# A down matrix in two freed rooms, weighted one-hots turned by TensorE, and p scaled by two engines

## The chip, the cores and the metric

The kernel runs on one core of one Trainium2 chip. The metric is the device time of one execution in microseconds (us). A core has five engines that run their own instruction lists side by side and wait for one another through semaphores: TensorE (PE, with its weight loads as PEld), VectorE (DVE), ScalarE (ACT), GpSimd (POOL) and SyncE (SP), which here issues nearly all transfers from HBM.

## What is computed

One decoder layer on 256 tokens of width 1024, in float32: two kinds of attention side by side (8 heads each), an output projection, and a mixture of experts in which each token goes to two of 32 experts.

```python
p = jax.nn.softmax(s, axis=-1)              # 16 heads, causal, 256 x 256
o = jnp.einsum('bhqk,bkhd->bqhd', p, v)
...
x = x + concat(rms_norm(o_a), rms_norm(o_b)) @ w_out
h = rms_norm(x)
g_sel = top_1(h @ w_router_group)           # 1 of 4 groups
e_top = top_2(expert logits in that group)  # 2 of its 8 experts
for each of the 32 experts:                 # HIDDEN = 256
    y = (silu(xb @ w_gate[e]) * (xb @ w_up[e])) @ w_down[e]
x = x + scatter_add(weight * y)
```

Each expert has 1 MB of gate, 1 MB of up and 1 MB of down weights; all 96 MB are read once.

## The kernel before

Tokens lie in two tiles of 128 (t = 0, 1), tokens on the partitions. After the input projections and the head norms comes the attention loop, `for j in range(PAIRS + 2)`, on all engines at once: pair j is heads 2j and 2j + 1. TensorE makes the scores (`scores`), VectorE masks them and takes the maximum (`mask_max`, L1430 to L1432, the maximum times the scale being a two-column operation at L1432), ScalarE the exponential with its row sum (`exponential`, L713), VectorE the reciprocal of the sums (`inverse`, L1446), POOL scales p by it (`normalise`, L560: 128x128 for tile 0 and 128x256 for tile 1), TensorE turns p in three 128x128 pieces (`turn`, L976), VectorE and ScalarE copy the turned p out (`head_pT`, L359), TensorE multiplies with the values (`values`, L992), VectorE scales that (`mixed`, L1441). In iterations 6 to 8 and after the loop TensorE also runs the output projection (`project_out`, L1002). VectorE's list in one iteration is: both `mask_max`, in some iterations a copy of turned heads (L341), `inverse(2j)`, `mixed(j-2)`, `inverse(2j+1)`, `head_pT`.

Then comes the router, and the experts in eight batches of four (`batch`), each expert with room for 32 tokens (C = 32). TensorE gathers the tokens of a batch with one-hot matrices (`gather`, L1102) that VectorE makes from each token's two keys (`one_hot`, L1540; in the first batch L1555), and VectorE scales them into `xg` (L1568). Per expert come `up` (gate and up at once, L1159; in the first expert apart, L1138), ScalarE's copy (`u_ready`, L786), `fold` (L1169), silu on ScalarE, the product on VectorE (L1627), `down` (L1186), and copies of its output by VectorE (L1634) and ScalarE. At the end of a batch `scatter` (L1197) adds the weighted outputs back with a matrix `back` (slots on the partitions, tokens along the row). VectorE makes `back` in `hot_and_back` from rows of the keys and weights that are the same on every partition (`key_bc`). Those rows are made once, in the first batch, by TensorE (`key_rows`, L1116, one group after each of the first two `up`) and copied by ScalarE into tile 1 of x. For the last batch, which is scattered expert by expert, POOL makes the four matrices `back_quarter` (L613 to L620).

Weights have several homes in SBUF: four slots of a ring and some freed rooms. EARLY_UP and EARLY_DOWN name the home of each of the first 16 experts. SyncE issues the loads in one list: `reload_up(e)` waits until the last user of the home has finished `up` (semaphore up_done counts them), `reload_down(e)` likewise with down_done. From expert 10 on the list goes up 10, down 9, up 11, down 10, and so on; from 20 on each expert takes the home of the one four before it.

```python
EARLY_UP = (2, 3, 0, 1, 4, 5, None, 6, 2, 3, 0, 1, 4, 5, 6, 0)
EARLY_DOWN = (2, 3, 0, 1, 4, 5, None, 2, 3, 0, 1, 4, 5, 2, 3, 0)
...
def reload_up(e):
    sp.wait_ge(s["up_done"], user_before(up_home, e) + 1)
    load_expert(sp, up_home(e // EB, e % EB)[0], e)
```

Of the kernel before, what the change touches and what calls it, by code (L numbers as in the profile page):

```python
# [24 lines left out]
P = 128  # L25
S = 256
NT = S // P
# [53 lines left out]
def layer(nc, a, out):  # L81
    with ExitStack() as ctx:
# [68 lines left out]
        w_r = mk_flat[:, 0:KT * (NG + NE)].rearrange("p (k n) -> p k n", k=KT)  # L151
# [20 lines left out]
        mx = mk_flat[:, 288:320].rearrange("p (h t) -> p h t", t=2)  # L172
        nmx = mk_flat[:, 320:352].rearrange("p (h t) -> p h t", t=2)
# [4 lines left out]
        row_base = mk_flat[:, 352:352 + NB]  # L178
        key_now = mk_flat[:, 360:364].rearrange("p (a t) -> p a t", a=2)
        m01 = mk_flat[:, 424:488].rearrange("p (t n) -> p t n", t=NT)  # L180
        key_w = sb("key_w", [P, 4, NT])
        quarter_col = sb("quarter_col", [P, EB])

        slot_col = sb("slot_col", [P, NB + OVB])
        e_key = mk_flat[:, 488:520]
        e_num, g_num = mk_flat[:, 520:552], mk_flat[:, 552:584].rearrange("p (g e) -> p g e", g=NG)
        totals = mk_flat[:, 584:616]
# [9 lines left out]
        def scratch_of(lo, n):  # L197
# [16 lines left out]
        key_bc = x_flat[:, KT * P:KT * P + 4 * S].rearrange("p (a t n) -> p a t n", a=4, t=NT)  # L214
# [3 lines left out]
        back2 = in_zone(2 * S).rearrange("p (a n) -> p a n", a=2)  # L218
# [7 lines left out]
        quarter_parts = in_zone(2 * S).rearrange("p (a n) -> p a n", a=2)  # L226
# [4 lines left out]
        ov = mk_flat[:, 616:616 + 3 * P]  # L231
# [10 lines left out]
            key_ready keybc_done keybc_ready hot_ready gath_done xg_ready up_done u_ready fold_done sil_ready g_ready  # L242
            down_done y_dve y_act back_ready scat_done weight_ready nb_ready ovk_ready ovt_done ov_ready y_out
            p_ready inverse_ready o_squared sum_done ssq_done raw_evac hot_half back_half y_stored dve_step act_step pool_step
            gate_done dn_second up_second_2 up_second_3 quarter_ready quarter_round y_out_act
# [47 lines left out]
        EARLY_DOWN = (2, 3, 0, 1, 4, 5, None, 2, 3, 0, 1, 4, 5, 2, 3, 0)  # L293
# [71 lines left out]
        def _(sp):  # L365
# [44 lines left out]

            for x, free in ((1, "score_done"), (0, "pv_done")):
# [11 lines left out]

# [20 lines left out]
            reload_down(7)  # L444
# [54 lines left out]
        def _(pool):  # L499
# [83 lines left out]
            for i in range(EB):  # L583
                step(pool.iota(slot_col[C * i:C * i + C, 0:NB], [[EB * KEY, NB]], base=i * KEY,
                               channel_multiplier=1, allow_small_or_imprecise_dtypes=True))
                step(pool.iota(quarter_col[C * i:C * i + C, :], [[KEY, EB]], base=(NE - EB) * KEY,
                               channel_multiplier=1, allow_small_or_imprecise_dtypes=True))
# [21 lines left out]
            pool.wait_ge(s["keybc_ready"], 2)  # L609
            pool.wait_ge(s["down_done"], 3 * EB)  # L610
# [1122 lines left out]
```

## Time and profile before

| | us |
|---|---|
| median of 3 runs | 345.31 (343.98 to 347.42) |
| the profiled execution | 345.25 |
| its span, first to last instruction | 343.4 |
| PE busy in the span | 323.0 (94%) |
| DVE busy | 146.6 (43%) |
| ACT busy | 108.3 (32%) |
| POOL busy | 78.6 (23%) |
| moved by DMA | 117.42 MB, mean 342 GB/s |

The profile page gives busy times as averages over the whole span; stages with different limits are mixed in them. The chain of waits follows the execution back from its last instruction: at each step to what released it. Its share is 64% TensorE and 20% DMA. A matmul's end is modelled, so a busy TensorE is not one at its peak. The granted TensorE clock is 0.988 of full speed on the mean.

### The profile page before, as it was taken

To read this page: it belongs to the slowest core of one execution; us is meant where nothing else is said; L and a number is where in the kernel's file an instruction comes from. 1 tells how busy PE (TensorE), PEld (TensorE's weight loads), DVE (VectorE), ACT (ScalarE), POOL (GpSimd) and SP (SyncE) were. 2 spreads that over 40 slices of the span, in tenths; PEclk is the share of its full clock that TensorE was granted. 3 is DMA by queue.
4 is the path that set the end of the run, shared out by engine and by line. 5 is a ranking of instruction groups with operands and counts; after the bars stand their busy time and mean duration, and the time that the engine had idled before them with its cause. 6 is when DMAs were issued, how large, how long until landed. Compare 5 with 4: busy or idle time off the path is not lost.

```text
span 343.4 us, 6173 instructions
## 1 busy us (share of the span) xinstructions
PE 323.0 (94%) x2282; PEld 184.7 (54%) x2282; DVE 146.6 (43%) x432; ACT 108.3 (32%) x289; POOL 78.6 (23%) x141
## 2 busy tenths in 40 slices
PE   7999999998999999999999999999999699787982
PEld 6444445456754547766557555574564276433441
DVE  1100855968843267516523425236351153231411
ACT  4004437268731116143132231322412121220211
POOL 0060964567873200000000000499000000000000
PEclk9999999999999999999999999999999899989999
DMA  8899930019999946389999999999999999999963
GB/s 296 333 405 414 403 161 2 1 51 422 338 424 389 398 201 245 124 333 422 423 420 425 425 366 423 423 421 420 421 422 417 424 426 413 426 423 412 414 245 130
DMA packets 23021, 117.42 MB, mean 342 GB/s; under 512 B 5712, under 2 KB 6224, under 8 KB 11344
## 3 DMA queue, kind: packets, MB, share of 16 engines
q1 hardware_dynamic: 22416, 116.28, 83.5%
q10 hardware_dynamic: 576, 0.74, 0.6%
q8 instruction: 19, 0.31, 0.4%
q14 instruction: 10, 0.08, 0.1%
HBM read 115.97 MB, written 1.05 MB: 341 GB/s over the span
## 4 chain that ended last, share of the span: by engine, by line
PE 64%; DMA 20%; DVE 6%; SPq 3%; POOL 2%; issue 2%; ACT 2%; DVEq 0%; ACTq 0%; POOLq 0%
DMA ring<-in_w_up 18%; PE bank L1159 12%; PE bank L1002 8%; PE bank L876 7%; PE bank L1102 6%; PE bank L1169 5%; PE bank L1186 5%; PE bank L1197 4%; PE bank L893 3%; SPq L469 3%; PE bank L917 2%; DMA gx<-in_attn_norm_g 1%; PE bank L966 1%; PE bank L1058 1%; PE bank L976 1%
## 5 line engine op out<-in xcount | busy, mean ns | idle before, releaser
L1634 DVE COPY zone<-bank 32x256 f32<-32x256 f32 x56 | 23.3, 416 | 58.8 <-PE bank L1186 58.4
L1159 PE MATMUL bank<-ring,x_sb 128*32 128x512 f32 x320 | 40.8, 629 | 5.5 <-DMA ring<-in_w_up 5.5
L1169 PEld LDWEIGHTS bank<-const,zone 128*128 128x128 f32 x256 | 31.6, 191 | 10.4 <-issue 4.6
L786 ACT COPY zone<-bank 128x512 f32<-128x512 f32 x28 | 16.4, 585 | 56.8 <-PE bank L1159 47.1
L1169 PE MATMUL bank<-const,zone 128*128 128x32 f32 x256 | 32.9, 272 | 0.1
L1102 PE MATMUL bank<-zone,actT 128*128 128x128 f32 x256 | 32.4, 280 | 0.1
L1102 PEld LDWEIGHTS bank<-zone,actT 128*128 128x128 f32 x256 | 29.7, 192 | 3.6 <-issue 2.5
L1002 PE MATMUL bank<-ring,actT 128*128 128x512 f32 x64 | 28.6, 595 | 0.0
L893 PE MATMUL bank<-ring,actT 128*128 128x512 f32 x64 | 28.5, 592 | 0.0
L777 ACT COPY zone<-bank 32x256 f32<-32x256 f32 x56 | 20.4, 365 | 24.7 <-PE bank L1186 24.4
L560 POOL TENSOR_SCALAR zone<-zone,rsum 128x128 f32<-128x128 f32 (+1 forms) x32 | 23.8, 763 | 11.2 <-DVE rsum L1446 11.2
L876 PE MATMUL bank<-ring,actT 128*128 128x416 f32 (+1 forms) x64 | 25.4, 555 | 0.6 <-DVE actT L1352 0.6
L1197 PE MATMUL bank<-zone 128*128 128x512 f32 x56 | 25.9, 605 | 0.0
L1186 PE MATMUL bank<-ring,zone 128*32 128x256 f32 x368 | 25.3, 393 | 0.6 <-DVE zone L1627 0.6
L596 POOL IOTA shared<- 128x224 f32 x1 | 0.8, 803 | 104.5 <-PE bank L1186 104.5
L1186 PEld LDWEIGHTS bank<-ring,zone 128*32 128x32 f32 x368 | 11.8, 114 | 16.5 <-issue 11.0
L795 ACT ACTIVATE zone<-bank 128x64 f32<-128x64 f32 x28 | 6.2, 223 | 42.5 <-PE bank L1169 42.5
L1159 PEld LDWEIGHTS bank<-ring,x_sb 128*32 128x32 f32 x320 | 9.0, 111 | 19.6 <-issue 12.6
L893 PEld LDWEIGHTS bank<-ring,actT 128*128 128x128 f32 x64 | 11.8, 190 | 13.4 <-issue 13.4
L876 PEld LDWEIGHTS bank<-ring,actT 128*128 128x128 f32 x64 | 12.0, 190 | 12.8 <-issue 11.8
L1197 PEld LDWEIGHTS bank<-zone 128*128 128x128 f32 x56 | 10.1, 189 | 15.9 <-issue 10.9
L1002 PEld LDWEIGHTS bank<-ring,actT 128*128 128x128 f32 x64 | 11.7, 190 | 12.6 <-issue 12.4
(233 smaller groups left out, 429.3 us busy)
## 6 DMA issues: line engine op xcount, KB each, us to landing
ring<-in_w_down SPq DMA_DIRECT2D x26, 1024.0 KB, 14.0
ring<-in_w_gate SPq DMA_DIRECT2D x23, 1024.0 KB, 11.8
ring<-in_w_up SPq DMA_DIRECT2D x23, 1024.0 KB, 13.9
ring<-in_w_in SPq DMA_DIRECT2D x8, 512.0 KB, 11.8
ring<-in_w_out SPq DMA_DIRECT2D x2, 2048.0 KB, 19.5
ring<-in_w_in SPq DMA_DIRECT2D x8, 464.0 KB, 8.4
extra<-in_w_gate SPq DMA_DIRECT2D x2, 1024.0 KB, 14.6
extra<-in_w_up SPq DMA_DIRECT2D x2, 1024.0 KB, 15.3
```

Of the source, the lines that this page charges most:

```text
L560: ins = pool.tensor_scalar(ap, ap, rsum[:, t, h:h + 1], None, ALU.mult)
L777: ins = act.copy(y_sb[C * i:C * i + C, 256 * q:256 * q + 256], B[7][C * q:C * q + C, 0:256])
L786: act.copy(u_sb.rearrange("p (g j n) -> p g j n", g=2, j=2), B[5][:, :].rearrange("p (g n j) -> p g j n", g=2, j=2)).then_inc(s["u_ready"], 1)
L876: ins = pe_.matmul(B[4 + 2 * c + t][:, 0:col[c + 1] - col[c]], actT[:, k, t * P:(t + 1) * P], w_in[:, k, col[c]:col[c + 1]], start=(k == 0 ...
L893: ins = pe_.matmul(B[bank][:, :], actT[:, k, t * P:(t + 1) * P], w_in[:, k, col[c]:col[c + 1]], start=(k == 0), stop=(k == KT - 1))
L1002: ins = pe_.matmul(B[bank][:, :], actT[:, k, t * P:(t + 1) * P], w_out[:, k, 512 * hf:512 * hf + 512], start=(k == 4 * g), stop=(k == 4 * ...
L1102: ins = pe_.matmul(B[bank][:, k * P:(k + 1) * P], hn[:, t, 4 * part + k, :], hot[:, t, :], start=(t == 0), stop=(t == NT - 1))
L1159: ins = pe_.matmul(B[5][C * j:C * j + C, :].rearrange("p (g n) -> p g n", g=2), x[:, k, C * i:C * i + C], weights[:, k, :, :], start=(k < ...
L1169: ins = pe_.matmul(B[6][:, C * c:C * c + C], u_sb[:, P * c:P * c + P], const[:, CS:CS + C], start=True, stop=True)
L1186: ins = pe_.matmul(B[7][C * q:C * q + C, 0:256], gT[:, j, :], weights[:, j, 256 * q:256 * q + 256], start=(j == 0), stop=(j == 1), skip_gr ...
L1197: ins = pe_.matmul(acc[t][hf][:, :], back[:, t * P:(t + 1) * P], y_sb[:, 512 * hf:512 * hf + 512], start=False, stop=False, skip_group_che ...
L1634: ins = dve.tensor_copy(y_sb[C * i:C * i + C, 256 * q:256 * q + 256], B[7][C * q:C * q + C, 0:256])
```

## The change

Three things are done together.

1. Expert 7's down matrix gets a home of its own, number 7, in two halves: the room of MoBA's keys (`mk`), free once they are turned, and tile 1 of x, free after the second norm. The first half is issued where the router weights were, the second after x1_rt 2. The router weights go to the rope tables' room instead, after the last mask. Small tables move out of `mk`. The downs from expert 8 on shift by one home; EARLY_UP stays.
2. `key_bc`, `key_rows` and the tables for them are gone. VectorE makes a weighted one-hot for each batch with tokens on the partitions (`weighted_hot`), TensorE turns it (`turn_hot`, two transposes after the first `up` of a batch) and VectorE copies it out as `back` (`back_out`). In the last batch TensorE makes the quarters (`turn_quarters`), and POOL's quarter one-hots are gone.
3. VectorE scales p of tile 0 right behind the reciprocal, POOL only tile 1; `turn` waits for each in turn.

```diff
-        EARLY_DOWN = (2, 3, 0, 1, 4, 5, None, 2, 3, 0, 1, 4, 5, 2, 3, 0)
+        EARLY_DOWN = (2, 3, 0, 1, 4, 5, None, 7, 2, 3, 0, 1, 4, 5, 2, 3)
...
-            return (i + 1) % EB, b - (i == 0)
+            return (i + 1) % EB, b - (i % 3 == 0)
...
+            def load_seventh_down(j):
+                sp.dma_start(seventh_down[j], a["w_down"][0, EB + 3].rearrange("(p j) n -> p j n", j=2)[:, j, :]).then_inc(s["seventh_in"], 16)
...
             sp.wait_ge(s["headT_done"], 4)
-            for dst, src in ((w_r[:, :, 0:NG], a["w_router_group"]), (w_r[:, :, NG:], a["w_router_expert"])):
-                sp.dma_start(dst, src[0].rearrange("(p k) n -> p k n", k=KT)).then_inc(s["wr_in"], 16)
+            load_seventh_down(0)
...
+            sp.wait_ge(s["max_ready"], 2 * H)
+            for dst, src in ((w_r[:, :, 0:NG], a["w_router_group"]), (w_r[:, :, NG:], a["w_router_expert"])):
+                sp.dma_start(dst, src[0].rearrange("(p k) n -> p k n", k=KT)).then_inc(s["wr_in"], 16)
             for x, free in ((1, "score_done"), (0, "pv_done")):
...
             load_expert(sp, 0, 2)
-
+            sp.wait_ge(s["x1_rt"], 2)
+            load_seventh_down(1)
...
             reload_up(9)
-            reload_down(7)
             reload_down(8)
...
             def normalise(h):
                 pool.wait_ge(s["inverse_ready"], h + 1)
-                for t in range(NT):
-                    ap = p_sb[:, h % 4, t * P:(2 * t + 1) * P]
-                    ins = pool.tensor_scalar(ap, ap, rsum[:, t, h:h + 1], None, ALU.mult)
-                ins.then_inc(s["p_ready"], 1)
+                wide = p_sb[:, h % 4, P:3 * P]
+                pool.tensor_scalar(wide, wide, rsum[:, 1, h:h + 1], None, ALU.mult).then_inc(s["p_ready"], 1)
...
             def turn(h):
-                pe_.wait_ge(s["p_ready"], h + 1)
+                pe_.wait_ge(s["p_first"], h + 1)
...
                 for j in range(3):
+                    if j == 1:
+                        pe_.wait_ge(s["p_ready"], h + 1)
...
             def inverse(h):
                 dve.wait_ge(s["exp_done"], h + 1)
                 dve.reciprocal(rsum[:, :, h], rsum[:, :, h]).then_inc(s["inverse_ready"], 1)
+                first = p_sb[:, h % 4, 0:P]
+                dve.wait_ge(s["inverse_ready"], h + 1)
+                dve.tensor_scalar(first, first, rsum[:, 0, h:h + 1], None, ALU.mult).then_inc(s["p_first"], 1)
...
+            def turn_hot(b):
+                pe_.wait_ge(s["hot_w_ready"], b + 1)
+                pe_.wait_ge(s["xg_ready"], 2 * b + 2)
+                for t in range(NT):
+                    ins = pe_.transpose(B[4][:, t * P:(t + 1) * P], hot_w[:, t, :], ident)
+                ins.then_inc(s["hot_w_turned"], 1)
+
+            def turn_quarters(part):
...
+                for w in range(2):
+                    for t in range(NT):
+                        lo = C * (2 * part + w)
+                        for q in range(4):
+                            ins = pe_.matmul(B[4][C * q:C * q + C, w * S + t * P:w * S + (t + 1) * P], hot_w[:, t, lo:lo + C], ident,
+                                             start=True, stop=True, skip_group_check=True)
...
                     up(b, i)
-                    if i < 2 and first:
-                        key_rows(i)
-                    elif i == 0 and gathered:
+                    if i == 0:
+                        turn_hot(b)
+                    if i == 0 and gathered and not first:
                         scatter(b - 1)
...
+            def weighted_hot(b, row, key):
+                for t in range(NT):
+                    dve.tensor_scalar(hot_w[:, t, :], row, key[:, 0, t:t + 1], key_w[:, 2, t:t + 1], ALU.is_equal, ALU.mult)
+                for t in range(NT):
+                    ins = dve.tensor_scalar(hot_part[:, t, :], row, key[:, 1, t:t + 1], key_w[:, 3, t:t + 1], ALU.is_equal, ALU.mult)
+                ins.then_inc(s["hot_w_half"], 1)
+                dve.wait_ge(s["hot_w_half"], b + 1)
+                dve.tensor_tensor(hot_w[:, :, :], hot_w[:, :, :], hot_part[:, :, :], ALU.add).then_inc(s["hot_w_ready"], 1)
...
+            def back_out(b, first=False):
+                dve.wait_ge(s["hot_w_turned"], b + 1)
...
+                dve.tensor_copy(back, B[4][:, 0:S]).then_inc(s["back_ready"], 1)
...
+                    if i == 1 and ahead:
+                        weighted_hot(b + 1, slot_row, key_now)
...
+            dve.wait_ge(s["weight_ready"], 1)
+            weighted_hot(0, slot_row, key_w)
             batch(0, first=True)
```

## Rows read from the trace of the kernel before

**Rows 1.** Chain of waits: start us, duration us, what the time went to.

```profile
94.41 3.43 PE bank L1002 x8
...
146.80 1.09 PE bank L1116 x8
...
150.55 1.09 PE bank L1116 x8
...
249.07 21.27 DMA ring<-in_w_up
```

**Rows 2.** The page's transfer rate in 40 slices of 8.6 us.

```profile
GB/s 296 333 405 414 403 161 2 1 51 422 338 424 389 398 201 245 124 333 422 423 420 425 425 366 423 423 421 420 421 422 417 424 426 413 426 423 412 414 245 130
```

**Rows 3.** Windows: length, busy us of five engines, clock, DMA share, GB/s last.

```profile
199.50:200.00 0.50, 0.50 (x16) 0.26 (x8) 0.00 (x0) 0.44 (x1) 0.00 (x0) 1.00 0.51 213
200.00:200.50 0.50, 0.50 (x10) 0.21 (x2) 0.08 (x1) 0.22 (x2) 0.00 (x0) 1.00 0.31 131
...
210.00:220.00 10.00, 10.00 (x76) 4.80 (x72) 4.72 (x16) 2.89 (x8) 1.28 (x2) 1.00 1.01 424
```

**Rows 4.** Timeline of SyncE's queue, next to each other: start us, us, what was issued.

```profile
187.81 0.33 SPq L323 DMA_DIRECT2D ring<-in_w_down  x1
199.55 0.33 SPq L319 DMA_DIRECT2D ring<-in_w_gate  x1
```

**Rows 5.** Timeline of VectorE among the experts; in brackets, idle before it and releaser.

```profile
144.55 0.69 DVE L1568 TENSOR_TENSOR x_sb<-bank,gf 128x512 f32<-128x512 f32 x1 [1.09 <-PE bank L1102]
...
210.96 0.48 DVE L1540 TENSOR_SCALAR zone<-tables,mk 128x128 f32<-128x128 f32 x2
...
222.41 0.84 DVE L1634 COPY zone<-bank 32x256 f32<-32x256 f32 x2 [2.27 <-PE bank L1186]
...
233.20 1.51 DVE L1540 TENSOR_SCALAR zone<-tables,mk 128x128 f32<-128x128 f32 x2
```

**Rows 6.** Timeline of TensorE and ScalarE: turns of p, and the first expert.

```profile
74.54 0.82 PE L976 MATMUL bank<-const,zone 128*128 128x128 f32 x6
...
146.92 0.58 ACT L786 COPY zone<-bank 128x512 f32<-128x512 f32 x1 [8.01 <-PE bank L1138]
...
147.72 0.98 PE L1169 MATMUL bank<-const,zone 128*128 128x32 f32 x8
```

**Rows 7.** Timeline of VectorE and POOL in the attention loop.

```profile
83.96 0.29 DVE L1430 CUSTOM_DVE_ANT_0 zone<-bank,const 128x128 f32<-128x128 f32 x1 [0.23 <-PE bank L966]
...
86.12 0.15 DVE L1446 RECIPROCAL rsum<-rsum 128x2 f32<-128x2 f32 x1
...
86.19 0.46 DVE L1441 TENSOR_SCALAR actT<-bank,go 128x256 f32<-128x256 f32 x1
...
86.36 2.98 POOL L560 TENSOR_SCALAR zone<-zone,rsum 128x128 f32<-128x128 f32 x4 [0.71 <-DVE rsum L1446]
...
86.74 0.17 DVE L1446 RECIPROCAL rsum<-rsum 128x2 f32<-128x2 f32 x1
...
87.76 0.29 DVE L1430 CUSTOM_DVE_ANT_0 zone<-bank,const 128x128 f32<-128x128 f32 x1 [0.38 <-PE bank L966]
...
89.49 0.57 DVE L1432 TENSOR_SCALAR mk<-mk 128x2 f32<-128x2 f32 x1
...
99.22 0.17 DVE L1432 TENSOR_SCALAR mk<-mk 128x2 f32<-128x2 f32 x1
```

**Rows 8.** Timeline of TensorE in the last batch.

```profile
316.33 1.92 PE L1159 MATMUL bank<-ring,zone 128*32 128x512 f32 x16 [2.30 <-DMA ring<-in_w_up]
318.07 1.05 PE L1248 MATMUL bank<-ring,zone 128*32 128x256 f32 x16
```

**Rows 9.** The page's costliest groups: line, operation, count, busy us, mean ns, idle before.

```profile
L1102 PE MATMUL bank<-zone,actT 128*128 128x128 f32 x256 | 32.4, 280 | 0.1
```

**Rows 10.** POOL's scaling of p by its line: ns min/median/max, and who waited.

```profile
L560 POOL TENSOR_SCALAR zone<-zone,rsum x32: 602/766/926, 71.2 to 102.8; 128x128 f32<-128x128 f32 x16, 128x256 f32<-128x256 f32 x16
...
  PEld bank L976: 0.8, 3
```

More of the change, by code:

```diff
@@ L787, in batch @@
                              B[5][:, :].rearrange("p (g n j) -> p g j n", g=2, j=2)).then_inc(s["u_ready"], 1)
-                    if first and i < 2:
-                        key_rows(i)
                     if i > 0 and ahead:
@@ L1175, in down @@
                 home, loads = down_home(b, i)
-                weights, place_in = (down_spare, s["third_down_in"]) if home is None else (down_w[home], dn_in[home])
+                if home is None:
+                    halves, place_in, loads = [down_spare[:, j, :] for j in range(2)], s["third_down_in"], 1
+                elif home == 7:
+                    halves, place_in, loads = seventh_down, s["seventh_in"], 2
+                else:
+                    halves, place_in = [down_w[home][:, j, :] for j in range(2)], dn_in[home]
                 pe_.wait_ge(s["g_ready"], n + 1)
-                pe_.wait_ge(place_in, 16 if home is None else 16 * loads)
-                if first and i == 0:
-                    pe_.wait_ge(s["keybc_ready"], 1)
-                else:
+                pe_.wait_ge(place_in, 16 * loads)
+                if not (first and i == 0):
                     pe_.wait_ge(s["y_dve"], n)
@@ L1545, in further_hot @@
                 for t in range(NT):
-                    dve.tensor_scalar(hot[:, t, :], row, key_w[:, 0, t:t + 1], None, ALU.is_equal)
+                    ins = dve.tensor_scalar(hot[:, t, :], row, key_w[:, 0, t:t + 1], None, ALU.is_equal)
+                ins.then_inc(s["hot_half"], 1)
                 return row, key_w
@@ new lines, in hot_ahead @@
+            def hot_ahead(b):
+                dve.tensor_scalar(key_now, key_w[:, 0:2, :], row_base[:, bass.ds(b + 1, 1)], None,
+                                  ALU.subtract).then_inc(s["now_ready"], 1)
+                dve.wait_ge(s["gath_done"], 2 * b + 2)
+                dve.wait_ge(s["now_ready"], b + 1)
+                row, key = one_hot(b + 1)
+                dve.wait_ge(s["hot_half"], b + 1)
+                one_hot_add(row, key)
+            def back_out(b, first=False):
+                dve.wait_ge(s["hot_w_turned"], b + 1)
@@ L1637, in batch @@
             def batch(b, first=False, gathered=True, ahead=True, apart=False):
-                if not first:
-                    hot_and_back(b, first, gathered, ahead)
+                if ahead and not first:
+                    hot_ahead(b)
+                    back_out(b)
                 if not gathered:
+                    dve.wait_ge(s["gath_done"], 2 * b)
+                    dve.wait_ge(s["hot_w_turned"], b)
+                    row, key = further_hot(b)
+                    dve.wait_ge(s["hot_half"], b)
+                    one_hot_add(row, key)
+                    weighted_hot(b, row, key)
                     gathered_out(0, 2 * b + 1)
                     gathered_out(1, 2 * b + 2)
+                    back_out(b)
                 for i in range(EB):
@@ L1655, in batch @@
                     if i == 1 and first:
-                        hot_and_back(b, first, gathered, ahead)
+                        hot_ahead(b)
+                        back_out(b, True)
+                    if i == 1 and ahead:
+                        weighted_hot(b + 1, slot_row, key_now)
                     if not ahead:
@@ L1669, in batch_last @@
                 b = NB - 1
-                hot_and_back(b, False, True, False)
+                for part in range(2):
+                    dve.wait_ge(s[("quarter_turned", "hot_w_turned")[part]], (1, NB)[part])
+                    dve.tensor_copy(back_quarter[:, 2 * part:2 * part + 2, :], B[4][:, :].rearrange("p (e n) -> p e n", e=2)
+                                    ).then_inc(s[("quarter_out", "back_ready")[part]], 1)
                 product(EB * b, False)
@@ L1698, in _ @@
                                       slot_row[:, 0:C].unsqueeze(1).to_broadcast([P, EB, C]), ALU.add)
-                for i in range(EB):
-                    dve.tensor_scalar(slot_col[C * i:C * i + C, NB:], B[6][C * i:C * i + C, 0:OVB],
-                                      slot_col[C * i:C * i + C, 0:1], float(-i * KEY), ALU.add, ALU.add)
                 dve.tensor_copy(eid_i[:, :], B[6][:, P:P + EB * OVB]).then_inc(s["ov_ready"], 1)
```

112 lines of the change are left out of this document (32 added, 80 removed).

## The prediction

> **What bounds the kernel now.** I read the chain of waits first. From 249 us on its long pieces are transfers of expert weights (one of 21.27 us starts at 249.07), so the end is set by the moment at which the stream of weights ends; before that the chain is TensorE almost alone [rows 1]. Then the transfer rate by slices: full from about 146 us, nearly nothing in the two slices from 51 to 69 us, and half empty or worse in the three from 120 to 146 us [rows 2]. So the last 185 us are one stream at about 424 GB/s, and a megabyte (1,048,576 bytes) costs 2.47 us in it.
>
> The question is then whether that stream is whole. It is not: around 200 us the rate falls to 213 and 131 GB/s for half a microsecond each [rows 3]. The reader should look at SyncE's queue there: after the down load at 187.81 nothing is issued until the gate load at 199.55 [rows 4]. By the code this is reload_up(15): expert 15 goes to home 0, whose user before it is expert 10, so it waits for up_done 11. What is issued between 146 and 187.81 is gate and up of experts 8 to 14 and down of 7 to 13, 21 loads of 1 MB: 21 x 2.47 = 51.9 us, from 147.4 to 199.3. The stream runs dry just when expert 15 is released, and the first bytes come some 1.4 us behind the issue (an estimate from the rate that is still low at 200.5 us). **The end therefore follows up_done 11, a TensorE event, and not the bytes ahead of it.** Behind the hole come 34 gates and ups and 18 downs, in both kernels: 52 x 2.47 = 128.6 us.
>
> **The preload.** Down 7 (two halves of 0.5 MB) leaves the stream. The first half is issued where the router weights were, the second after x1_rt 2; the idle slices [rows 2] have room for 2 x 1.24 us, so they cost nothing there. If the stream were whole this would give 2.47 us. But EARLY_UP is not changed, so expert 15 still waits for up_done 11: 20 loads end at 196.8 instead of 199.3 and the hole grows. I book **0** for the preload. The downs 8 to 15 then use homes one expert older or the same, which never delays them; 16 to 18 wait one expert longer. The tightest is down 17, issued now at about 222.4, when expert 13's output is taken [rows 5]; one expert later is roughly 226, and the 11 loads issued after the hole last until about 201 + 27 = 228. Covered, by 2 us. The router weights move behind max_ready 16; what queues behind them on SyncE are experts 5 and 4, with some 10 us of earlier loads still running and a pause of the stream before 130 us to absorb them. They are read only near 129 us: 0.
>
> **Batches 0 to 2, up to up_done 11.** The two key_rows groups (1.09 us each on the chain [rows 1]) go. The first hides ScalarE's copy: that ends at 146.92 + 0.58 = 147.50 and the fold begins at 147.72 [rows 6], so only 0.2 is won. The second comes off whole: 1.09. In their place each batch turns two one-hots. Six transposes take 0.82 [rows 6], so two are 0.27. In batch 0 they stand under the same copy. They need weighted_hot(0) first: VectorE is free at 144.55 + 0.69 = 145.24 [rows 5], then four scalings (two take 0.48 [rows 5], so 0.96) and an add (nearest, a 128x256 write: 0.46 [rows 7]) end at 146.7, just as TensorE comes, at 146.8. Batches 1 and 2 pay 0.27 each. VectorE's other new work hides: weighted_hot of the next batch (1.4 us) fits the 2.27 us in which it waits for the down product [rows 5]; without this cover it would delay the next down by as much. Sum: -0.2 - 1.09 + 0.54 = **-0.75 us** (bounds: -1.6 if both groups come off whole, +0.3 if weighted_hot(0) is a microsecond late).
>
> POOL's quarter one-hots (off the chain) become TensorE work in the last batch: two groups of 16 products with 32-column weights, the same columns as eight of 256, which take 1.05 [rows 8]. 2 x 1.05 fits the 2.30 us for which TensorE then waits for weights [rows 8]. If they ran like the 128-column gathers (32.4 us for 256 instructions, so 8.1 for 64 [rows 9]) some 5 us would be uncovered; the 32-column form is the nearer, so 0.
>
> **Attention.** In pairs 2 to 5 (about 80 to 94 us) VectorE sets the pace: between two pairs it idles 0.23 and 0.38 us of some 3.8 [rows 7]. Each head now adds a 128x128 scaling (0.24) behind its own reciprocal, which so far the next instruction followed after 0.07 (86.12 to 86.19) and which now must end (0.15 to 0.17): +0.09. Two heads: 0.66. Behind the self-wait are queued mixed, the second reciprocal, head_pT and the next mask_max; TensorE's values and scores wait for those. POOL keeps tile 1 (0.93, the longest of its group [rows 10]) and starts it 0.09 after the reciprocal now (86.36), so VectorE, whose own wait is shorter, should go first. But its second scaling comes 0.46 + 0.17 = 0.63 after the first, while POOL still has 0.3 to go.
>
> What VectorE does beside a busy POOL is seen at 233.20: two such scalings take 1.51 instead of 0.48 [rows 5]. So I add a block of 0.3: 0.96 a pair. The Trainium skill, page "SBUF — State Buffer", section "Who interferes with whom", gives the rule: a tensor_scalar in a two-port mode and a GpSimd instruction exclude each other, and the one that issues second stands until the first has ended. The trace agrees (1.51 against 0.48). By that rule the block is the rest of POOL's instruction, by the row about 0.5 a scaling; the two differ by little here.
>
> Against 0.96 stand the idle time (0.2 to 0.4) and what a shorter POOL gives back: a two-column scaling of mask_max takes 0.57 beside POOL and 0.17 without it [rows 7]. That leaves about 0.5 a pair, 2.0 for four; the first two pairs wait for ScalarE and hide theirs. TensorE's waits for POOL's scaling are 0.8 us, three times, in all [rows 10]; I take 0.3 as won. From 94.41 on TensorE is gapless through project_out [rows 1], so what is lost by then stays: **+1.7 us**. Bounds: 0 (no block, and all of the 0.8 won: 4 x (0.66 - 0.4) - 0.8), and about +9 (each scaling behind a whole POOL instruction: 4 x (0.66 + 1.86 - 0.3)).
>
> **Sum.** The profiled execution took 345.25 (span 343.4), the median is 345.31, so either base gives the same. 345.25 - 0.75 + 1.7 = **346.2 us**.
>
> **Rivals.** (1) VectorE is not held, because scores or ScalarE are late as often: attention costs about 0.4, and the time is 345.25 - 0.75 + 0.4 = 344.9. For it speak the idle 0.23 and 0.38; against, the pair at 87.76 to 91.7 that leaves VectorE none. (2) The other side: POOL gets in first at each reciprocal, as both are released by one semaphore, and VectorE stands 0.93 per head. Then 2.2 us a pair and four pairs give +9: 353.5. It decides (over 1%) from two such pairs on. Against it the 0.09 lag. The Trainium skill, page "SBUF — State Buffer", section "Who interferes with whom", makes this a matter of which engine issues first; the order of these two is not in the rows. (3) The preload pays: the stream is not held at expert 15, since attention costs nothing and up_done 11 comes 1.6 to 2.2 earlier: 345.25 - 2.0 = 343.2, with 2.47 as the most. Against it: it needs all of key_rows and free turns. (4) The change does not do what it says: down 7 waits for its second half. It should land by 138, and expert 7 is the last of the second batch, after three downs and four ups that come later: not likely.
>
> **How the numbers follow.** Forecast 0.58 (own range 345.4 to 348), rival 1 0.18, rival 2 0.12, rival 3 0.10, others 0.02. Rivals 1 and 3 lie inside the low end, 343.2; the upper end goes a little past the forecast's to 349.4, towards rival 2, leaving out most of it: about 2 in 10 stay outside. A measurement of this kernel can tell about 1% from no change (its runs span 343.98 to 347.42). Faster by over 1% (below 341.9) only from rival 3 with every bound at its good end: 0.05. Slower (above 348.8): rival 2 and the forecast's tail, 0.16. Within: 0.79.
>
> **What would show it.** Right: the hole near 200 us is about 3 us instead of 1.4, the gate load of expert 15 is still issued on up_done 11, and between the first product of the first batch and that event TensorE needs 0.75 less. The first project_out starts near 96 instead of 94.41, and half of the new scalings of VectorE last 0.5 or more. Wrong, if the hole is gone, if project_out starts at 94.4 or earlier, or if TensorE waits for hot_w_ready in the first batch.

## The result and the profile after

| | before | after |
|---|---|---|
| median of 20 runs, us | 345.71 (343.98 to 348.94) | 343.36 (342.69 to 345.67) |
| ratio | | 0.9942 [0.9922, 0.9962] |
| the profiled execution (span) | 345.25 (343.4) | 342.69 (340.8) |

The change makes the kernel 0.6% faster: within 1%, but clearly on the other side of no change than the forecast of 346.2, at the low end of its range. The page of the changed kernel, its busy times, transfer rate and chain shares:

```profile
PE 324.7 (95%) x2344; PEld 186.0 (55%) x2344; DVE 151.5 (44%) x457; ACT 107.4 (32%) x287; POOL 53.1 (16%) x97
...
GB/s 300 331 401 414 403 178 2 1 33 427 397 422 316 419 287 303 130 314 419 422 423 424 426 283 424 427 416 422 421 419 424 419 425 417 426 417 418 407 292 128
...
PE 67%; DMA 12%; DVE 6%; SPq 4%; ACT 4%; issue 2%; POOL 2%; DVEq 0%; ACTq 0%; POOLq 0%
```

POOL has lost 25 us of work (its quarter one-hots and tile 0's part of the scaling). Against [rows 2] the dent near 200 us is deeper: 283 instead of 366 in that slice. The windows around it and SyncE's queue, to be held against [rows 3, 4]; the last column is GB/s:

```profile
196.00:196.50 0.50, 0.50 (x9) 0.18 (x12) 0.11 (x1) 0.22 (x1) 0.00 (x0) 1.00 0.66 279
196.50:197.00 0.50, 0.50 (x12) 0.20 (x8) 0.50 (x3) 0.00 (x0) 0.00 (x0) 1.00 0.43 180
197.00:197.50 0.50, 0.50 (x12) 0.17 (x8) 0.50 (x3) 0.00 (x0) 0.00 (x0) 1.00 0.31 131
197.50:198.00 0.50, 0.50 (x14) 0.15 (x7) 0.47 (x2) 0.00 (x0) 0.00 (x0) 1.00 0.15 66
198.00:198.50 0.50, 0.50 (x16) 0.24 (x8) 0.10 (x1) 0.48 (x1) 0.00 (x0) 1.00 0.04 16
198.50:199.00 0.50, 0.50 (x11) 0.26 (x3) 0.12 (x1) 0.22 (x2) 0.00 (x0) 1.00 0.22 49
199.00:199.50 0.50, 0.50 (x7) 0.50 (x6) 0.48 (x2) 0.49 (x2) 0.00 (x0) 1.00 1.79 229
199.50:200.00 0.50, 0.50 (x7) 0.36 (x10) 0.22 (x1) 0.27 (x2) 0.00 (x0) 1.00 0.30 98
200.00:200.50 0.50, 0.50 (x8) 0.13 (x4) 0.22 (x1) 0.08 (x1) 0.00 (x0) 1.00 0.80 328
```

```profile
181.43 0.43 SPq L322 DMA_DIRECT2D shared<-in_w_down  x1
198.01 0.33 SPq L318 DMA_DIRECT2D ring<-in_w_gate  x1
```

The nine windows moved 0.69 MB where 424 GB/s would have moved 1.91: the hole (the stretch in which the stream runs dry) is worth 2.9 us. The same sum over the dent of the kernel before (199.0 to 201.5) is 1.1 us. Expert 15 is issued 1.54 earlier than before (198.01 against 199.55). What lands behind the hole comes earlier by nearly the same: TensorE's waits for the up weights of experts 23, 27 and 28 end at 268.81, 298.64 and 306.10, before at 270.39, 300.21 and 307.67, each 1.57 or 1.58 earlier. Expert 27's up, first in the kernel before, then in the changed one:

```profile
300.21 2.69 PE L1159 MATMUL bank<-ring,x_sb 128*32 128x512 f32 x16 [1.87 <-DMA ring<-in_w_up]
```

```profile
298.64 2.91 PE L1151 MATMUL bank<-ring,x_sb 128*32 128x512 f32 x16 [1.87 <-DMA ring<-in_w_up]
```

The end of this wait is called the landing of expert 27 below, and it is counted from the start of the first gather, so that what comes earlier by then drops out.

The first experts on TensorE's timeline, where the two key_rows groups of [rows 1] stood:

```profile
140.07 3.84 PE L1081 MATMUL bank<-zone,actT 128*128 128x128 f32 x32
143.84 0.64 PE L1130 MATMUL bank<-ring,x_sb 128*32 128x256 f32 x8
144.69 1.50 PE L1130 MATMUL bank<-ring,x_sb 128*32 128x256 f32 x24 [0.21 <-DVE x_sb L1570]
146.18 0.44 PE L1095 MATMUL bank<-const,zone 128*128 128x128 f32 x2
146.95 1.08 PE L1161 MATMUL bank<-const,zone 128*128 128x32 f32 x8 [0.34 <-ACT zone L765]
```

From the first gather's start to the fold it is 6.88 us (before 147.72 - 140.68 = 7.04). The two turns (L1095) hide under ScalarE's copy, and their input is just there when they start at 146.18: VectorE's last step of weighted_hot(0) starts at 145.70 and takes 0.42. The last batch, where TensorE now makes the quarters (L1108):

```profile
306.10 1.92 PE L1151 MATMUL bank<-ring,zone 128*32 128x512 f32 x16 [0.33 <-DMA ring<-in_w_up]
307.84 1.06 PE L1108 MATMUL bank<-const,zone 128*32 128x128 f32 x32
308.83 3.70 PE L1192 MATMUL bank<-zone 128*128 128x512 f32 x8
312.46 1.08 PE L1108 MATMUL bank<-const,zone 128*32 128x128 f32 x32
313.47 1.08 PE L1161 MATMUL bank<-const,zone 128*128 128x32 f32 x8
314.48 1.92 PE L1151 MATMUL bank<-ring,zone 128*32 128x512 f32 x16
```

1.06 and 1.08, and the 2.30 us for which expert 29's up waited [rows 8] are gone.

In attention the first project_out starts on the timeline at 93.64 instead of 94.24. A quarter of a microsecond of that is there already at the first full-width turn of heads (56.44 instead of 56.69); from that turn on it is 37.20 against 37.55. VectorE's list in one pair, against [rows 7]:

```profile
86.20 0.15 DVE L1443 RECIPROCAL rsum<-rsum 128x2 f32<-128x2 f32 x1
86.39 0.29 DVE L1446 TENSOR_SCALAR zone<-zone,rsum 128x128 f32<-128x128 f32 x1
86.59 0.48 DVE L1438 TENSOR_SCALAR actT<-bank,go 128x256 f32<-128x256 f32 x1
86.99 0.16 DVE L1443 RECIPROCAL rsum<-rsum 128x2 f32<-128x2 f32 x1
87.18 0.36 DVE L1446 TENSOR_SCALAR zone<-zone,rsum 128x128 f32<-128x128 f32 x1
87.38 0.55 DVE L358 COPY zone<-bank 128x384 f32<-128x384 f32 x1
88.04 0.29 DVE L1427 CUSTOM_DVE_ANT_0 zone<-bank,const 128x128 f32<-128x128 f32 x1
```

Scaling and self-wait cost what was forecast: it starts 0.19 behind the reciprocal (before, the next instruction followed after 0.07) and the next instruction follows 0.20 later, 0.32 a head. But that is not what the pair costs. What TensorE waits for from 74 us on shows why; first the kernel before, then the changed one (waiter, what it waits for, us in all, times, longest):

```profile
PE bank L992 <- DVE zone L359: 0.6, 1, 0.6
PE bank L938 <- DVE shared L341: 0.5, 1, 0.5
PE bank L966 <- DVE shared L341: 0.4, 1, 0.4
PE bank L976 <- POOL zone L560: 0.2, 1, 0.2
```

```profile
PE bank L971 <- DVE zone L358: 0.8, 1, 0.8
PE bank L915 <- DVE shared L340: 0.6, 1, 0.6
```

1.7 us of waits in 20 us before, 1.4 after. The split takes two short waits off TensorE (0.4 for VectorE and 0.2 for POOL) while two others grow by 0.3. The chain of waits says the same. From 82.6 on the chains of both kernels follow TensorE, but the kernel before leaves it at 87.73, runs over VectorE, and reaches project_out only behind three of POOL's scalings (91.41 to 93.82); the changed kernel stays with TensorE alone up to project_out. The kernel before, then the changed one:

```profile
87.06 0.67 PE bank L966 x4
...
91.41 2.41 POOL zone L560 x3
```

```profile
82.64 0.61 PE bank L915 x4
...
93.80 3.44 PE bank L981 x8
```

### The profile page after: what moved, and what is told of

It is laid out like the page before. It is cut to its first block, busy times and chain, and to the rows that moved or that the text cites. A ratio compares the mean times of both kernels' runs of the same rounds, so it can differ in the third digit from the quotient of the medians.

```text
span 340.8 us, 6289 instructions
## 1 busy us (share of the span) xinstructions
PE 324.7 (95%) x2344; PEld 186.0 (55%) x2344; DVE 151.5 (44%) x457; ACT 107.4 (32%) x287; POOL 53.1 (16%) x97
## 4 chain that ended last, share of the span: by engine, by line
PE 67%; DMA 12%; DVE 6%; SPq 4%; ACT 4%; issue 2%; POOL 2%; DVEq 0%; ACTq 0%; POOLq 0%
DMA ring<-in_w_up 12%; PE bank L1151 12%; PE bank L981 8%; PE bank L1081 7%; PE bank L853 7%; PE bank L1161 6%; PE bank L1181 6%; PE bank L1192 5%; SPq L474 4%; PE bank L827 2%; PE bank L894 2%; PE bank L943 2%; ACT zone L696 2%; PE bank L971 1%; PE bank L955 1%
## 5 line engine op out<-in xcount | busy, mean ns | idle before, releaser
L1181 PE MATMUL bank<-ring,zone 128*32 128x256 f32 x352 | 23.9, 391 | 0.6 <-DVE zone L1625 0.6
L564 POOL TENSOR_SCALAR zone<-zone,rsum 128x256 f32<-128x256 f32 x16 | 15.5, 977 | 18.1 <-DVE rsum L1443 18.1
L696 ACT ACTIVATE zone<-zone,tables 128x128 f32<-128x128 f32 (+1 forms) x32 | 14.2, 444 | 11.2 <-DVE tables L1429 11.2
L1570 DVE TENSOR_TENSOR x_sb<-bank,gf 128x512 f32<-128x512 f32 x14 | 9.7, 692 | 17.4 <-PE bank L1081 17.4
```

The source lines that it names most:

```text
L696: ins = act.activation(p_sb[:, i % 4, t * P:(2 * t + 1) * P], s_sb[:, i % 3, t * P:(2 * t + 1) * P], ACT.Exp, bias=nmx[:, i, t:t + 1], sca ...
L1181: ins = pe_.matmul(B[7][C * q:C * q + C, 0:256], gT[:, j, :], halves[j][:, 256 * q:256 * q + 256], start=(j == 0), stop=(j == 1), skip_gro ...
```

## The experiments

Theory: the prediction's sum with its attention term replaced, that is, the end follows expert 15's release, the one-hots move that release by 0.93, the split by 0.35, and the preload deepens the hole. Rivals: the split costs (the forecast's 1.7); one part alone brings the gain; the end of the kernel is chance.

**The split alone.** Only part 3 of the change, in the kernel before.

```diff
+                dve.tensor_scalar(first, first, rsum[:, 0, h:h + 1], None, ALU.mult).then_inc(s["p_first"], 1)
...
+                pool.tensor_scalar(wide, wide, rsum[:, 1, h:h + 1], None, ALU.mult).then_inc(s["p_ready"], 1)
```

> The kernel before with the split of p's scaling alone (tile 0 on VectorE, tile 1 on POOL); loads and one-hots as before. Theory S (the split costs, as the prediction had it): the first project_out starts 1.7 us later than 94.41 and the time is about 347.0. Theory G (the split gains, since VectorE's idle time and the end of its clashes with POOL pay for the scaling, while the last pair no longer waits for POOL): project_out starts 0.3 to 0.6 us earlier and the time is 0.4 to 0.6 us below the kernel before, ratio about 0.9985.

345.29 us, ratio 0.9987 [0.9955, 1.0019]. From the turn of heads to project_out 37.20, and the chain from 82.7 to project_out is TensorE alone, as in the changed kernel. So Theory G held: by this stretch the split costs nothing and gives about 0.35, and the 1.7 is refuted (it would be a ratio of 1.005). The interval also holds no change, as those of the next four runs do; what a part is worth is therefore read from stretches of the profiled executions.

**The change without the split.** The lines of the diff above taken out of the changed kernel.

> The changed kernel with the split undone: POOL scales both tiles again. Theory S: 1.7 us faster than the changed kernel, about 341.7. Theory G: 0.4 to 0.6 us slower than it, about 343.9, and the gain over the kernel before is still about 1.7 us, all of it from the one-hots and the end of the stream.

344.48 us, ratio 0.9973 [0.9938, 1.0007], near Theory G's 343.9. Yet here the stretch was 36.89, as if the split cost 0.3. The later runs show which value is the usual one: without the split it is 37.55, 37.58 and 37.55 in the kernel before, 37.55 and 37.59 with the one-hots alone, 37.62 in the experiment x11 below; with it 37.19 to 37.22 in seven executions of six kernels. 36.89 stands alone, and VectorE's list shows where it comes from: two of its two-column scalings in `mask_max` took 0.18 and 0.17 us here (at 88.31 and 89.11), in the kernel before 0.48 and 0.57 (at 88.44 and 89.49, beside a busy POOL), together 0.70 more.

**Down 7 in the stream.** The changed kernel without the preload, the homes of the downs as before.

```diff
-        EARLY_DOWN = (2, 3, 0, 1, 4, 5, None, 7, 2, 3, 0, 1, 4, 5, 2, 3)
+        EARLY_DOWN = (2, 3, 0, 1, 4, 5, None, 2, 3, 0, 1, 4, 5, 2, 3, 0)
...
-            load_seventh_down(0)
...
             reload_up(9)
+            reload_down(7)
             reload_down(8)
```

> The changed kernel with down 7 put back into the stream (homes of the downs as before, no early halves); the router weights stay in their new place. Theory H (the end follows up_done 11, so a load less ahead of it is worth nothing): the hole near 198 us shrinks to what it was before, about 1.4 us, expert 15's gate load is issued at the same 198.0, and the time is that of the changed kernel within 0.3 us. Theory P (the preload pays): 2.0 to 2.5 us slower, about 345.6. In between, about 1 us slower: a hole that lets all transfer engines run dry evens them out for the tail.

344.69 us, ratio 0.9976 [0.9943, 1.001]; the release is as in the changed kernel, 57.94 behind the first gather, and yet the landing of expert 27 comes 159.19 behind it instead of 158.57. The time is neither within 0.3 of the changed kernel's (Theory H) nor 345.6 (Theory P), but in between, 1.3 above; and the hole is 0.5 (the windows from 199 to 202 at 295, 360 and 393 GB/s), not the 1.4 of Theory H.

**The one-hots alone.** Of the change only part 2.

> The changed kernel without the preload (down 7 back in the stream, homes of the downs as before) and without the split of p (POOL scales both tiles): only the weighted one-hots are left of the change. Theory A (the parts add up; the one-hots are worth what the first gather to expert 15's release shows, 58.87 us before and 57.94 in the changed kernel): that stretch is 57.9, expert 15 is issued near 198.6 (before 199.55), the landings TensorE waits for at experts 23 and 27 come 0.9 earlier than before, and the time is about 344.8 against 345.7. Rival B (the one-hots also shorten the end, by making POOL idle in the last batch and leaving the down homes alone): the time from expert 15's issue to TensorE's last instruction is 134.0 as in the changed kernel instead of 135.1, and the time is 343.8. Rival C (the one-hots give nothing without the preload, because the stream itself then sets the pace): expert 15 is issued at 199.3 or later and the time is 345.5.

345.44 us, ratio 0.9986 [0.9953, 1.0018]. The release comes 57.94 behind the gather (before 58.87), as Theory A has it, but the landings and the time do not: expert 27's landing comes 159.61 behind the gather, before 159.53. An earlier release alone does not bring these weights sooner. That the bytes ahead of expert 15 then set the time is argued, not shown: a hole of 0.7 is left (311, 270 and 385 GB/s from 199 to 202).

**Down 7 issued late.** The homes of the changed kernel, but both halves of down 7 behind gate and up of expert 9.

```diff
-            load_seventh_down(0)
...
-            load_seventh_down(1)
...
             reload_up(9)
+            load_seventh_down(0)
+            load_seventh_down(1)
             reload_down(8)
```

> The changed kernel with all its homes, but both halves of down 7 are issued where the kernel before issued down 7 (behind gate and up of expert 9) instead of ahead of the first batch: the stream carries 1 MB more before expert 15, the order and the homes of everything behind are those of the changed kernel. What is to be told apart is why the stretch from expert 15's issue to TensorE's last instruction was 133.94, 134.04 and 134.04 in three executions with the preload and 134.29 to 136.82 in five without it. Theory D (the dry stream is what does it: it is empty when expert 15 is issued, and what follows starts on an idle queue): the stream is now full until about 199, that stretch is 134.9 or more, and the time is about 344.7. Theory O (the order does it: the downs of experts 16 to 18 are issued one expert later, behind ups that are needed sooner): the stretch is 134.0 (within 0.2) and the time within 0.4 of 343.4. Both: expert 15 is issued on up_done 11, 57.9 after the first gather.

345.33 us, ratio 0.9976 [0.9941, 1.0011]. The windows of this kernel around the release, last column GB/s:

```profile
198.00:199.00 1.00, 1.00 (x24) 0.39 (x12) 0.59 (x2) 0.46 (x1) 0.00 (x0) 1.00 0.95 401
199.00:200.00 1.00, 1.00 (x15) 0.73 (x7) 0.58 (x2) 0.71 (x3) 0.00 (x0) 1.00 1.07 442
```

No hole at all: the same release, 57.95 behind the gather, meets a stream that is still full, and expert 27 lands 160.16 behind the gather. From expert 15's issue to TensorE's last start it is 137.71. Theory D held against Theory O: the order behind the release does not bring the gain, the megabyte ahead of it does. Why the stream is whole here, while with the same bytes and the same release it lacked 0.5 and 0.7 us in the two runs above, and why expert 27 still lands 0.3 to 1.0 later than there, is open.

**Expert 15 in another home.** The changed kernel with gate and up of expert 15 in the old home of expert 8, and the homes behind it shifted so that each is still taken from the expert four before; down 14 goes to the two rooms of down 7.

```diff
-        EARLY_UP = (2, 3, 0, 1, 4, 5, None, 6, 2, 3, 0, 1, 4, 5, 6, 0)
+        EARLY_UP = (2, 3, 0, 1, 4, 5, None, 6, 2, 3, 0, 1, 4, 5, 6, 2)
-        EARLY_DOWN = (2, 3, 0, 1, 4, 5, None, 7, 2, 3, 0, 1, 4, 5, 2, 3)
+        EARLY_DOWN = (2, 3, 0, 1, 4, 5, None, 7, 2, 3, 0, 1, 4, 5, 7, 2)
...
-            return (i + 1) % EB, b - (i % 3 == 0)
+            return (i + 3) % EB, b - (i < EB - 1)
...
```

> The changed kernel with expert 15's gate and up in home 2 (free after expert 8) instead of home 0, down 14 in expert 7's two rooms, down 15 in home 2, and the four ring slots taken in the order 3, 0, 1, 2 from expert 16 on, so that no load waits long for its home. Theory H: the hole near 198 us is gone and the end comes up to 3 us earlier, about 340.4; up to 1 us of that may be lost where TensorE is late in the last batch. Theory T (the last batches on TensorE set the end, not the stream): the hole is gone but the time stays at 343.

342.16 us (341.46 to 343.86), ratio 0.9877 [0.9829, 0.9926]. The hole is closed:

```profile
198.00:199.00 1.00, 1.00 (x20) 0.39 (x12) 0.53 (x2) 0.52 (x1) 0.00 (x0) 1.00 0.99 418
199.00:200.00 1.00, 1.00 (x15) 0.79 (x8) 0.64 (x2) 0.71 (x3) 0.00 (x0) 1.00 0.99 418
200.00:201.00 1.00, 1.00 (x11) 0.46 (x14) 0.41 (x2) 0.31 (x2) 0.00 (x0) 1.00 1.03 434
```

Expert 15's gate is issued at 188.28, and expert 27 lands 157.15 behind the gather. This is the fastest kernel of the study. Its 342.16 lies between Theory H's 340.4 and Theory T's 343. Part of the gain is lost at the end in its profiled execution (the longest of its six): expert 28's up takes 3.64 instead of 1.92, at a granted clock of 0.50, and behind it TensorE waits for no more weights.

**The same, with down 7 late.** The edit of "Down 7 issued late" in the kernel above.

> The kernel x4 (expert 15 in expert 8's old home, so that it doesn't wait for up_done 11) with down 7 issued within the stream, behind expert 9, instead of ahead. Theory A (the preload was worth nothing in the changed kernel only because the stream ran dry; with the hole closed each megabyte ahead counts): no hole near 199, and the landings for which TensorE waits (experts 23 and 27) come 2.0 to 2.5 later than in x4 by the distance from the first gather (127.3 and 157.2 there), with the time near 343.9 against 342.2. Rival B (the stream is not the bound there, TensorE is): those landings move by under 1 and the time is within 0.6 of 342.2.

344.97 us, ratio 0.9986 [0.9957, 1.0015]. Expert 27's up on TensorE's timeline, here and in the kernel above:

```profile
301.86 1.92 PE L1155 MATMUL bank<-ring,x_sb 128*32 128x512 f32 x16 [1.78 <-DMA ring<-in_w_up]
```

```profile
297.69 1.92 PE L1155 MATMUL bank<-ring,x_sb 128*32 128x512 f32 x16 [0.18 <-DMA ring<-in_w_up]
```

From the first gather (142.43 and 140.54) that is 159.43 and 157.15: with the hole closed the preload is worth 2.28 us, nearly the 2.47 of a megabyte. Theory A held; the time moved by 2.8, more than its 1.7.

**That kernel without the split.**

> The kernel x4 with the split of p undone (POOL scales both tiles). Theory G (the split gives 0.35 when alone and takes 0.3 beside the preload, as four profiles have it: 37.55 without either, 37.20 with the split, 36.89 with the preload and no split, from the first turn of heads to the first project_out): that stretch is 36.9, the time 0.3 below x4's, 341.9. Rival R (36.89 was chance): the stretch is 37.5 and the time 0.3 above, 342.5.

343.49 us (341.94 to 343.97), ratio 0.9913 [0.9882, 0.9945]. The stretch is 37.62: Rival R held there, and POOL's scalings are on the chain again (91.07 to 94.07). The time is 1.3 above the kernel with the split where 0.3 was expected, but the intervals overlap.

**VectorE scales both tiles.** POOL's scaling of tile 1 in the changed kernel is given to VectorE too.

```diff
-                pool.tensor_scalar(wide, wide, rsum[:, 1, h:h + 1], None, ALU.mult).then_inc(s["p_ready"], 1)
...
+                dve.tensor_scalar(wide, wide, rsum[:, 1, h:h + 1], None, ALU.mult).then_inc(s["p_ready"], 1)
```

> The changed kernel, but VectorE scales p of both tiles and POOL none: per head one 128x256 scaling (about 0.3 to 0.4 us) more on VectorE, and no POOL instruction beside VectorE in the attention pairs. Theory S (VectorE paces the middle pairs, as the prediction has it): each of four pairs grows by 2 x 0.35 = 0.7 less the relief from POOL (0.1 to 0.2), so the first project_out comes 2 us later than the 93.6 of the changed kernel, near 95.7, and the time is 345.4. Theory G (VectorE is not what paces the pairs; idle time takes up the work): project_out within 0.5 of 93.6 and the time within 0.6 of 343.4. Theory P (the collision with POOL is what costs, so that without POOL the pairs run faster): project_out before 92.9 and the time near 342.5.

346.80 us, ratio 1.0039 [1.0009, 1.0069]; the stretch is 40.21, 3.0 more than in the changed kernel. TensorE's waits from 74 us on:

```profile
PE bank L970 <- DVE zone L358: 2.5, 3, 1.3
PE bank L914 <- ACT shared L340: 0.7, 2, 0.4
PE bank L914 <- DVE shared L340: 0.6, 1, 0.6
PE bank L942 <- DVE shared L340: 0.3, 1, 0.3
```

4.1 us instead of 1.4, nearly the whole 3.0. Theory S held, with 3.0 for its 2: from 82 to 95 us the chain is now VectorE. So VectorE had room for a 128x128 scaling a head, but not for a 128x256 one (0.35) besides. Nor was it alone: POOL still adds up squares there, and the two scalings that met this took 0.90 and 0.82.

**Second and third executions.** For the end of the kernel three executions without an edit, and one of the one-hots alone.

> The changed kernel once more, for a second profiled execution. Theory H (its gain of 1.1 us at the end is a property of the kernel): from expert 15's issue to TensorE's last instruction 134.0 again (132.9 to 134.4), the last up half lands 2.5 to 3 earlier than in the first profile of the kernel before, at 326 to 326.7. Theory T (it is chance, from where the granted clock falls to half and how the last transfers lie in the queue): that stretch differs by 0.7 or more between two executions of one kernel.

> The kernel before once more, for a second profiled execution. Theory H: from expert 15's issue to TensorE's last instruction 135.1 again, the last up half lands near 329. Theory T: that stretch differs by 0.7 or more from 135.1, towards the 134.0 of the changed kernel or past it. Either way, the stretch from the first full-width turn of heads to the first project_out, 37.55 in the first profile, shows how far one value of it can be trusted: within 0.1 under the reading that the split of p gives 0.35, otherwise not.

> The kernel before, a third profiled execution, for the end alone: from the landing of expert 27's up, for which TensorE waits, to TensorE's last instruction it took 34.48 and 35.34 in two executions. Theory E (the end is longer in the kernel before, because the last half of expert 31's up lands later behind expert 27's: 28.4 and 28.8 us against 27.6 with the new one-hots): 34.4 or more again, and the last half lands 28.3 or more behind. Theory T (chance): 33.3 to 33.6.

> The one-hots alone, a second profiled execution, for the end alone. Theory E (the new one-hots shorten it): from the landing of expert 27's up to TensorE's last instruction 33.3 again, the last half of expert 31's up 27.6 behind expert 27's. Theory T (chance): 34.4 or more, as in the kernel before.

They took 343.87, 347.69, 345.08 and 347.32 us. From expert 15's issue to TensorE's last start the changed kernel took 134.04 again, as its Theory H has it (the last half landed at 327.16, later than forecast, as that execution was 0.8 late by the first gather). The kernel before took 136.82 after 135.14: a difference of the size of its Theory T, but away from the changed kernel. In the third execution of the kernel before the last half landed 28.12 behind expert 27 and the end came 33.76 behind it, which neither theory had; with the one-hots alone the 27.60 is Theory E's, but the end came 36.05 behind, as Theory T has it. The stretches in us, from the traces:

| kernel | first gather to expert 15's issue | first gather to expert 27's up | that to the last half of expert 31's up | that to TensorE's last start |
|---|---|---|---|---|
| before | 58.87, 58.89, 58.88 | 159.53, 160.37, 159.79 | 28.83, 28.41, 28.12 | 5.65, 6.93, 5.64 |
| one-hots alone | 57.94, 57.94 | 159.61, 159.82 | 27.62, 27.60 | 5.64, 8.45 |
| after without the split | 57.94 | 158.57 | 27.67 | 5.64 |
| after | 57.94, 57.94 | 158.57, 158.65 | 27.63, 27.63 | 5.78, 5.70 |

The first column is the same to 0.02 in executions of one kernel. The third tells the kernels apart: with the new one-hots and the homes of the kernel before or after, the last half lands 0.5 to 1.2 sooner behind expert 27. The last column differs by 1.3 and 2.8 between executions of one kernel. The windows at the end of the one-hots' second execution; the last three columns are granted clock, DMA share and GB/s:

```profile
330.00:332.00 2.00, 1.07 (x8) 0.96 (x8) 0.22 (x1) 0.22 (x1) 0.00 (x0) 1.00 0.42 164
332.00:334.00 2.00, 1.72 (x16) 0.68 (x16) 0.00 (x0) 0.00 (x0) 0.00 (x0) 0.54 0.09 35
334.00:336.00 2.00, 2.00 (x18) 1.60 (x18) 0.42 (x1) 0.37 (x1) 0.00 (x0) 0.61 0.01 2
```

TensorE waited 0.25 us for weights and then 1.21 for VectorE; behind that the granted clock was 0.54 and 0.61, that is, at the lower of its two levels (1.2 of 2.4 GHz) most of the time, and the end took 8.45 instead of 5.64.

## Why the prediction was wrong

**The attention term failed.** It put VectorE in charge of the middle pairs and booked +1.7; measured -0.35. The prices of its parts were good in part: 0.33 forecast and 0.32 measured for scaling and self-wait. Three things were not:

- The pace. VectorE's short idle times were read as VectorE setting the pace from 80 to 94 us. The chain of the kernel before has VectorE there up to 82.5 and from 87.76 to 90.74, TensorE from 82.66 to 87.73, and POOL from 90.83 to 93.82. What the split took off the chain is this last piece; what then sets the time is TensorE's own work, and that is 0.35 shorter. All seven executions of the six kernels with the split have TensorE alone there, and all seven of the kernels in which POOL scales both tiles have POOL's scalings.
- The cover. Not VectorE's idle time was to be counted, but TensorE's waits: 1.7 us from 74 us to project_out. VectorE's pairs start up to 0.3 later than before (88.04 against 87.76 [rows 7]), yet TensorE waits for it only 1.4, against 1.5 before. The pair that was held against rival 1, which leaves VectorE no idle time, left TensorE only two short waits, and these are the two that the split removed.
- The block beside POOL. Booked 0.3 a pair, measured none on VectorE's list; half of the new scalings were to last 0.5 or more, and 4 of 16 took 0.36 to 0.46, the others 0.29. The second scaling does wait: it ends 0.13 behind POOL's first instruction (POOL's two take 1.92 from 86.45, so the first ends at about 87.41, half of that; VectorE's ends at 87.18 + 0.36 = 87.54; 0.13 to 0.15 in the pairs at 75, 83 and 91 us). But it starts 0.79 behind the first scaling, not 0.63, when POOL has only 0.23 to go, and the next instruction still starts 0.20 later. The Trainium skill, page "SBUF — State Buffer", section "Who interferes with whom", has the later of the two stand until the first has ended; the trace agrees with that as far as it goes, 0.07 to 0.17 a scaling.

Instead of 345.25 - 0.75 + 1.7 the attention row makes it 344.15: this one term is 2.05 of the 2.84 us between forecast and median.

**The batches** were right up to the release: -0.75 forecast, -0.93 measured. Batch 0 saves 1.28 (forecast 0.2 + 1.09 = 1.29). In batches 1 and 2 the turns were dearer and the scatter behind them cheaper; the chain of the changed kernel:

```profile
165.58 0.37 PE bank L1095 x2
165.95 3.43 PE bank L1192 x8
```

0.37 instead of 0.27, but the scatter takes 3.43 where it took 3.63, so a batch pays 0.17.

**The hole and the release** came as forecast: a hole of 2.9 where about 3 was forecast, and expert 15 on up_done 11. But the step from the release to the end failed. The prediction has the end follow up_done 11 and not the bytes ahead of it, so it booked the preload at nothing and the batches at their full worth. Four executions with the preload in place have expert 27's landing 158.57 to 158.71 behind the gather (the changed kernel twice, without the split, and with VectorE scaling both tiles); eight executions of five kernels without it (the kernel before, the split alone, the one-hots alone, and down 7 in the stream or late) have 159.19 to 160.37. So the preload is worth about 1.1 (means 158.6 and 159.8). The one-hots alone move the release by 0.93 and this landing by 0.2 (means 159.7 and 159.9), which does not show beside the spread: for this landing they need the preload. That the preload needs the one-hots was not tried, since down 7 takes the room of key_bc. The even shift of release and landings in the first pair of profiles, 1.54 and 1.57, is therefore in part luck. Release and bytes as two bounds about a microsecond apart are a reading that fits these numbers; the open ends of "Down 7 issued late" stand beside it. Rival 3 came closest in time (343.2): attention did cost nothing and the preload did pay, though 1.1 and not 2.0 to 2.5, and the release still held the stream.

**The last batch** costs nothing that shows, as booked: 1.06 + 1.08 in the time of a wait.

**The end** was taken as unchanged and was not. The means of the table: to expert 27 159.90 before and 158.61 after, to the last half 28.45 and 27.63. With attention that is -0.35 - 1.29 - 0.82 = -2.46, beside the measured -2.35; with landings that spread by 0.8 the close agreement is partly luck. So about 0.8 came from the stretch behind expert 27, which the prediction put at nothing. It goes with the new one-hots in the eight executions of the table (28.12 to 28.83 in three without them, 27.60 to 27.67 in five with them); what in them does it is open. It is not theirs in every order of homes: with expert 15's new home and down 7 late it was 28.25. An attempt to tell POOL's lost work from TensorE's new quarters was not made.

## What to carry to other kernels

Price an engine's extra work by the waits of the engine that the chain follows in that stage, not by its own idle time: here 0.64 us more a pair on VectorE were free, because TensorE waited only 1.7 us in 20 and POOL was the last in the chain, and a 128x256 scaling a head more cost 3.0. Where a stream starves just as a release comes, an earlier release alone need not pay: 0.93 brought nothing that shows at expert 27, and with a megabyte less ahead of it 1.1 of that megabyte's 2.47 came through. Moving the release out of the way (another home for one expert) made the same preload worth 2.28 us. A landing in one profiled execution can be 0.8 us off; the stretches of TensorE ahead of the release repeated to 0.07, but for one outlier of 0.7.

## What was not expected of the hardware

A scaling of VectorE that stood behind POOL for 0.07 to 0.17 us did not hold the next instruction: the copy behind it started 0.20 later each time, whether the scaling lasted 0.29 or 0.46. This is not so for longer blocks: behind a two-column scaling of 0.57 (at 92.66 in the changed kernel) the next instruction started 0.48 later, behind one of 0.17 it started 0.12 later.

The same up of expert 28 took 3.64 us behind a wait of 2.02 to 2.04 for weights in five kernels (the split alone, down 7 late, VectorE scaling both tiles, and expert 15's new home with and without the split), 2.75 behind 2.03 in the third execution of the kernel before, and 1.92 behind 2.02 with expert 15's new home and down 7 late. The granted clock was 0.50, the lower level, in the windows of the first kind and 1.00 in the last: whether the clock is granted in full behind such a wait is not the same in every execution.
